# Level copies ahead of the next products, the diagonal level ahead of the last projection, and cosine products on GpSimd

**Trace summary.** How to read it: one execution, slowest core, us unless ns; L and a number is a source line. 1 busy time by engine, 2 the same in 40 slices (tenths; PEclk the granted TensorE clock), 3 DMA queues, 4 the chain that set the end, 5 groups by cost and what they waited for, 6 DMA issues and landing times.

```text
span 2523.2 us, 45753 instructions
## 1 busy us (share of the span) xinstructions
PE 2434.6 (96%) x17188; PEld 2288.6 (91%) x17188; DVE 1624.6 (64%) x3772; ACT 848.0 (34%) x2205; POOL 281.4 (11%) x374
## 2 busy tenths in 40 slices
PE   5989999999999999999999999999999999999999
PEld 4878889888888878999999999988889999999998
DVE  6686664664664653695887884334629958888634
ACT  2542120344211112222665550022532246655300
POOL 0020110001010001011111111100300101111211
PEclk8999999999999999999999999999999999999999
DMA  9328888422887853499999999964037989999997
GB/s 368 111 101 305 301 287 318 164 74 80 308 305 282 301 214 101 144 414 378 375 403 384 406 407 414 392 234 132 18 101 273 415 330 407 407 375 415 405 415 297
DMA packets 172064, 729.14 MB, mean 289 GB/s; under 512 B 19216, under 2 KB 19728, under 8 KB 146960
## 3 DMA queue, kind: packets, MB, share of 16 engines
q1 hardware_dynamic: 143568, 523.86, 55.7%
q0 software_dynamic: 27648, 201.34, 19.7%
q10 hardware_dynamic: 704, 2.10, 0.4%
HBM read 724.07 MB, written 1.05 MB: 287 GB/s over the span
## 4 chain that ended last, share of the span: by engine, by line
PE 84%; DMA 7%; DVE 5%; ACT 2%; issue 2%; SPq 0%; DVEq 0%; ACTq 0%
PE banks L732 36%; PE lev L1101 22%; PE banks L1047 20%; DMA ring<-in_peer_u 3%; DMA extra<-in_ada 3%; PE lev L732 2%; DMA arena<-in_ada 1%; DVE arena L1748 1%; PE lev L1028 1%; PE banks L1028 1%; ACT arena L1361 0%; ACT arena L1335 0%; PE lev L873 0%; DVE arena L1832 0%; DVE arena L1968 0%
## 5 line engine op out<-in xcount | busy, mean ns | idle before, releaser
L732 PE MATMUL banks<-hT,ring 128*128 128x256 f32 (+1 forms) x3024 | 631.9, 370 | 22.6 <-ACT hT L1279 22.4
L732 PEld LDWEIGHTS banks<-hT,ring 128*128 128x128 f32 x3024 | 554.0, 192 | 97.5 <-issue 21.7
L1047 PE MATMUL banks<-hT,ring 128*128 128x160 f32 x4096 | 579.7, 301 | 3.0 <-DMA ring<-in_peer_u 3.0
L1101 PE MATMUL lev<-arena,ring 128*128 x4096 | 576.5, 301 | 0.0
L1047 PEld LDWEIGHTS banks<-hT,ring 128*128 128x128 f32 x4096 | 559.2, 190 | 5.1 <-issue 2.1
L1101 PEld LDWEIGHTS lev<-arena,ring 128*128 128x128 f32 x4096 | 558.9, 190 | 0.0
L1719 POOL DMA_INDIRECT arena<-in_peer_rows,keysb x192 | 184.0, 958 | 1139.0 <-DVE consts L2126 681.5
L732 PE MATMUL banks<-arena,ring 128*128 128x256 f32 (+2 forms) x1648 | 284.7, 334 | 5.5 <-issue 4.2
L732 PEld LDWEIGHTS banks<-arena,ring 128*128 128x128 f32 x1648 | 258.7, 192 | 30.3 <-issue 4.6
L2173 DVE SCALAR_TENSOR_TENSOR extra<-consts,chT 128x192 bf16<-128x192 f32 x640 | 223.7, 408 | 17.8 <-ACT arena L1408 17.7
L2138 DVE CUSTOM_DVE_ANT_0 arena<-arena 128x1024 f32<-128x1024 f32 x64 | 78.2, 1221 | 166.3 <-DMA arena<-in_peer_rows,keysb 166.3
(11 more groups left out here) (280 smaller groups left out, 2296.4 us busy)
## 6 DMA issues: line engine op xcount, KB each, us to landing
ring<-in_peer_u SPq DMA_DIRECT2D x256, 512.0 KB
ring<-in_peer_v SPq DMA_DIRECT2D x256, 512.0 KB
ring<-in_stream_first SPq DMA_DIRECT2D x192, 512.0 KB
arena<-in_ada SPq DMA_DIRECT2D x104, 512.0 KB, 5.5
extra<-in_ada SPq DMA_DIRECT2D x88, 512.0 KB, 5.3
ring<-in_stream_nsa SPq DMA_DIRECT2D x45, 512.0 KB
ring<-in_stream_fox SPq DMA_DIRECT2D x41, 512.0 KB
arena<-in_peer_rows,keysb POOLq DMA_INDIRECT x192
```

Of the source, the lines that this page charges most:

```text
L732: ins = nc.tensor.matmul(o, lhsT, rhs, start=start, stop=stop, **kw)
L1047: ins = nc.tensor.matmul(banks[k // 2 % 4][:, (k % 2) * ND:(k % 2 + 1) * ND], ring[:, u % RING, c], hT[:, c, NS:T], start=c == 0, stop=c = ...
L1101: ins = nc.tensor.matmul(lev[c // 4][:, (c % 4) * T + NS:(c % 4 + 1) * T], ring[:, u % RING, c], a[:, bass.ds(g, 1), k], start=False, stop ...
```

**Old kernel.**

| what | before |
|---|---|
| median of 3 runs | 2523.4 us (2522.47 to 2524.72) |
| the profiled execution, its own time | 2524.96 us |
| its span | 2523.2 us |
| TensorE busy | 2434.6 us (96%) |
| VectorE busy | 1624.6 us (64%) |
| ScalarE busy | 848.0 us (34%) |
| GpSimd busy | 281.4 us (11%) |
| granted clock of TensorE, mean | 0.988 |
| chain of waits, share of the span | PE 84%, DMA 7%, DVE 5%, ACT 2%, issue 2% |

**Reference program.**

```python
parts = jnp.split(h @ w_in[l], split_idx, axis=-1)
aq, ak, av, bq, bff, bfb, bi, bg, cq, ck, cv = parts
o_a = mixer_a(...)   # q, k = axial_rope(rms_norm(.)); softmax(q k * scale) v
o_b = mixer_b(...)   # the recurrence below, forward and on the flipped sequence
o_c = mixer_c(...)   # rms_norm, softmax with distances, no rotation
x = x + g1 * (jnp.concatenate([o_a, o_b, o_c], axis=-1) @ w_out[l])
...
def step(state, inp):                      # mixer B, one chunk
    b = jnp.cumsum(l_, axis=2)
    dec = jnp.where(mask, jnp.exp(b[:, :, :, None, :] - b[:, :, None, :, :]), 0.0)
    attn = jnp.einsum('bhtk,bhsk,bhtsk->bhts', q_, k_, dec)
    o = o_inter + jnp.einsum('bhts,bhsv->bhtv', attn, v_)
...
_rope_half: [x1 * cos - x2 * sin, x2 * cos + x1 * sin]
```

**Modification.** Four edits. On TensorE, level 5 moves from behind projection 10 to behind projection 9, and the first scores wait for seven level copies of a layer in place of eight (the output of mixer B still waits for eight). On VectorE, in each step of the level loop the level copy moves from behind the decay products to ahead of them. The cosine products of the rotation move from VectorE to GpSimd, which signals a new semaphore. The first half of the rotation moves from step 6 of the loop to step 7, in front of the second half.

```diff
--- before.py
+++ after.py
@@ -910,8 +910,10 @@
                     else:
                         tile_T(b, 0, hT, None)
                         tile_T(b, 1, hT, filled("in", l, k)[0])
-                    if k >= 5:
+                    if k >= 5 and k < 10:
                         level(l, k - 5)
+                    if k == 9:
+                        level(l, 5)
                     if k == 6:
                         stat("statA", l, 2, "sqA", l + 1)
                     if k == 8:
@@ -922,7 +924,7 @@
                             mm(b[:, :], rot, rawA[:, 2 * i:2 * i + 2], signal=filled("rot", l, i)[0])
                 for k in (6, 7):
                     level(l, k)
-                pe.wait_ge(sem("lev_freed"), NLEV * (l + 1))
+                pe.wait_ge(sem("lev_freed"), NLEV * (l + 1) - 1)
                 pe.wait_ge(sem("qkA"), l + 1)
                 pe.wait_ge(sem("vz_ready"), l + 1)
                 def outputs_B():
@@ -1700,6 +1702,10 @@
                 G.tensor_scalar(gain, gain, SCALE, 1.0, ALU.mult, ALU.mult).then_inc(sem("q_gains"), 1)
             pool.wait_ge(sem("consts_in"), 16)
             for l in range(DEPTH):
+                for i in range(2):
+                    pool.wait_ge(*filled("rot", l, i))
+                    x2 = rawA[:, 2 * i:2 * i + 2]
+                    G.tensor_tensor(x2, x2, cos.unsqueeze(1).broadcast_to([P, 2, T]), ALU.mult).then_inc(sem("cos_done"), 1)
                 attention(("att", l), units_of(l), l * NATT)
                 for k in range(FC):
                     g = l * FC + k
@@ -1929,7 +1935,7 @@
                     x2, r2 = rawA[:, 2 * i:2 * i + 2], ropec[:, 2 * i:2 * i + 2]
                     seq(V.tensor_tensor(r2, bank_of("rot", l, i)[:, :].rearrange("p (a t) -> p a t", a=2), bc(sin), ALU.mult),
                         freed("rot", l, i)[0], freed("rot", l, i)[1])
-                    seq(V.tensor_tensor(x2, x2, bc(cos), ALU.mult))
+                    wait(sem("cos_done"), 2 * l + i + 1)
                     seq(V.tensor_tensor(x2, x2, r2, ALU.add))
 
                 def keys_A():
@@ -1938,7 +1944,7 @@
                     seq(V.tensor_scalar(kzA[:, 1], rawA[:, 3], half[:, 1:2], None, ALU.mult), "qkA")
 
 
-                beside = {3: norm_A, 6: lambda: rotary_A(0), 7: keys_A}
+                beside = {3: norm_A, 7: lambda: (rotary_A(0), keys_A())}
                 for step in range(NLEV + 2):
                     if step < NDEC:
                         k, m = step, P >> step
@@ -1948,13 +1954,6 @@
                         seq(V.tensor_tensor(d, c2, ref, ALU.subtract), "diffs")
                     if step == 1:
                         do_ada(ADA_LEVELS[l])
-                    if 0 <= step - 1 < NDEC:
-                        k = step - 1
-                        if k == 0:
-                            wait(*freed("in", l, 3))
-                        wait(sem("decays"), (l * NDEC + k + 1) * 4)
-                        V.tensor_tensor(ek[:, k % 2], ek[:, k % 2], fk, ALU.mult).then_inc(sem("keys_decayed"), 1)
-                        seq(V.tensor_tensor(eq[:, k % 2], eq[:, k % 2], qB, ALU.mult), "queries_decayed")
                     if step >= 2:
                         k = step - 2
                         g = l * NLEV + k
@@ -1967,6 +1966,13 @@
                             mk = lmask[:, k - 2].bitcast(U32).unsqueeze(1).broadcast_to([P, 8, P])
                             seq(V.copy_predicated(ATd.rearrange("p h t q -> p (h t) q"), mk, src.rearrange("p h t q -> p (h t) q")),
                                 "lev_freed")
+                    if 0 <= step - 1 < NDEC:
+                        k = step - 1
+                        if k == 0:
+                            wait(*freed("in", l, 3))
+                        wait(sem("decays"), (l * NDEC + k + 1) * 4)
+                        V.tensor_tensor(ek[:, k % 2], ek[:, k % 2], fk, ALU.mult).then_inc(sem("keys_decayed"), 1)
+                        seq(V.tensor_tensor(eq[:, k % 2], eq[:, k % 2], qB, ALU.mult), "queries_decayed")
                     if step in beside:
                         beside[step]()
                 def roots_B(k):
```

**Forecast.** The prediction took TensorE to bound the kernel where the change acts. Two layers at 3.5 us made 7.0 us less, 2516.4 us, with a little lost 2516.8 us, 8 in 10 from 2514.5 to 2520.5.

**Effect.** Change in run time: -0.27%.

The kernel after the change takes 2516.9 us (median of 14 runs, 2514.17 to 2520.14) against 2523.65 us of the kernel before (14 runs beside it, 2520.9 to 2526.74). The ratio is 0.9973, with a 95% interval of 0.9966 to 0.998: 6.75 us less by the medians. The span of the profiled execution went from 2523.2 to 2515.5 us.

The account below looks back on a forecast made before the run.

Parts of the forecast that it names:

- the stop would vanish: Before the first attention scores: TensorE's idle wait for the last two level copies goes away, 3.5 us a layer.
- a level copy ahead of the decay products would hardly delay a level: In the level loop: a copy in front of the next products could delay them; level 3 moves by some 0.2 us.
- 1.1 forecast: In the level loop: the normalization no longer waits for the copy of 1.22 us, which returns 1.1 us.
- The way to a slower time: Level loop: copies hold four levels' products back 1.3 us each, 5.2 us a layer against 3.5 won; 2526.8 us; slower 0.03.
- TensorE's work stays the same: On TensorE: its work is unchanged by the change, so the gain was counted as 3.5 us a layer.
- the shift passes through behind the scores: Behind the first scores: the 3.5 us a layer was expected to pass through, since the same engines trigger the loads there.
- waiting for one copy is part of the gain: Before the first scores: they wait for copy 6 alone, 1.30 us, run under level 7; copy 7 runs under the scores.
- a little is lost later: On the whole time: a little of the 7.0 us is lost, so 2516.8 us in place of 2516.4 us.

**Why the prediction was right in its size, and where it was wrong on the way.**

- **The main cause, as measured.** In each layer TensorE stood for 3.55 us before the first attention scores, waiting for level copies (VectorE's copies of mixer B's products out of PSUM) at the end of VectorE's queue, and ran the scores behind the stop at half the clock. After the change the stop is gone, and VectorE's maximum over the third pair of scores, which the attention behind it follows, comes 3.8 to 3.9 us earlier in each layer, counted from ScalarE's first copy of values behind projection 9. That is 7.7 us in two layers against 6.75 us in the measured times (2523.65 to 2516.9).
- **That the stop would vanish: right.** The forecast was 3.5 us a layer. The first scores start right behind the last level, 3.6 us earlier (140.02 to 136.43 us). The move of level 5 is not enough: with it alone, 3.38 us of the stop remained, since VectorE had the same queue to work off. With all of the change but this move, 2.96 us remained, since VectorE waited 3.80 us for level 5 first. But that kernel kept the first half of the rotation behind copy 5, the copy of level 5; ahead of it, its 1.45 us would fit in that wait, and by an estimate from these rows a stop of about 1.5 us would remain. How much the shorter queue brings without the move is therefore open.
- **That a level copy ahead of the decay products would hardly delay a level: right.** The forecast was 0.2 us at level 3. It began 0.25 us later (109.24 to 109.49 us), and the normalization began 1.04 us earlier (97.26 to 96.22 us; 1.1 forecast). The way to a slower time, four levels held back by 1.3 us each, did not come about: levels 1, 2 and 4 began within 0.04 us of where they did.
- **That TensorE's work stays the same: wrong.** Its number of products did, their time did not. The stop took the granted clock down to 0.50, and the first two pairs of scores took 3.58 us; without the stop they take 1.78 us at 1.00. With throwaway products in the stop and no other change, the clock stayed at 1.00, the third maximum came 1.6 to 1.7 us earlier and the time fell to 0.9985 of that before (0.9976 to 0.9994). So the clock is 1.6 to 1.7 us of the 3.8 to 3.9 us a layer; the remaining 2.2 us is VectorE's queue, whose last level copy (copy 7) ends 2.2 us earlier (17.45 to 15.28 us from the same point). The price hangs on what stands behind: with all of the change but the move of level 5 the clock fell to 0.53, yet VectorE never waited for the slow scores.
- **That the shift passes through behind the scores: wrong at the maxima, right behind them.** By idle time and clock the scores of the third pair start 5.7 us earlier (147.54 to 141.84 us), but their maximum comes only 3.78 us earlier (148.66 to 144.88 us). VectorE now works without a pause through copy 7, three reciprocals of 1.75 us and three maxima, and TensorE waits a little for the exponentials behind them instead. What the clock added was largely taken by this queue, and so 3.5 us a layer came out nearly right: two missed terms of opposite sign, which is luck. From the third maximum to the end of the attention the shift did pass whole (3.89 us at both in layer 1).
- **That waiting for one copy is part of the gain: wrong.** With the wait for all eight copies put back into the kernel after, the scores came 1.45 us later and the maxima at the same time, to 0.02 us.
- **That a little is lost later: the traces agree for layer 0, and the rest is open.** The 3.79 us at the end of layer 0's attention are 3.15 us when layer 1 begins, at its first exponentials (490.54 to 487.39 us); between lie transfers that TensorE and VectorE wait for, in both kernels. At the end of layer 1's attention 7.04 us stand (588.48 to 581.44 us). From there the distance between the two traces grows to 10.0 us (at 1163 us of the trace before) and is 7.1 us again at 1841 us, with waits on transfers in between, which no experiment here took apart.
- **The two small parts.** With the cosine products back on VectorE the third maximum comes 0.59 us later, with the decay products ahead of the copies 0.47 to 0.49 us later. Each is less than the work moved (1.45 and 1.3 us), since VectorE stands idle for 0.77 us before copy 6 in the kernel after.

**What to carry to other kernels.**

Before a stop of TensorE is priced at its length, read the granted clock behind it and the queue that waits next: a stop can cost more than it shows, and the next engine can keep back what is won. Where one engine's queue ends in the work that others wait for, try both, freeing its inputs early and shortening it: here the first alone left 3.38 us of 3.55 us. Edits that each cost little to undo need not be worthless together: here the cosine products and the order of the copies share 0.77 us of slack, and by an estimate undoing both would cost 1.45 + 1.3 - 0.77 = 2.0 us a layer, which no run tried. When one edit is taken back to test the others, take back with it what was placed to suit it.

**What the runs showed of the hardware.**

A stop of TensorE of 2.96 us was followed by products at a granted clock of 0.53, one of 3.38 us by 0.55, one of 3.55 us by 0.50, and stops of 0.61, 0.72 and 1.45 us by 1.00.

GpSimd and VectorE kept each other waiting. Timeline of the kernel after, layer 0: VectorE's decay product beside GpSimd's two cosine products; the first ran from 114.25 to 115.34 us.

```profile
114.25 1.09 POOL L1708 TENSOR_TENSOR arena<-arena,consts 128x512 f32<-128x512 f32 x1 [106.95 <-PE banks L732]
114.29 2.13 DVE L1975 TENSOR_TENSOR arena<-arena 128x1024 f32<-128x1024 f32 x1
...
115.30 2.07 POOL L1708 TENSOR_TENSOR arena<-arena,consts 128x512 f32<-128x512 f32 x1
```

VectorE's decay product, 1.22 us elsewhere in this trace, took 2.13 us: it ended at 116.42, about 1.1 us after GpSimd's first product had ended at 115.34. GpSimd's second, begun meanwhile, took 2.07 us in place of 1.09 and ended 0.95 us after VectorE's. The Trainium skill, "SBUF — State Buffer", section "SBUF: two separate sides", calls the ports that the two share an exclusive lock, held for a whole instruction; the trace agrees, with one product at a time. It cost nothing here: VectorE stood idle for 7.98 us behind this product, until level 4 was there to copy.
